# The odd layer of a two-layer encoder: from stages with barriers to one pipeline of 72 tile steps

### What is the reference?

```python
def dsa_attend(q, q_idx, w_idx, q_pos, k, v, k_idx, k_pos, t5_d, n_sel):
    dots = jnp.einsum('bqhe,bke->bqhk', q_idx, k_idx) * (D_IDX ** -0.5)
    score = jnp.einsum('bqh,bqhk->bqk', w_idx * (H_IDX ** -0.5), jax.nn.relu(dots))
    score = jnp.where(chunk_visible(q_pos, k_pos), score, NEG)
    _, sel = lax.top_k(score, n_sel)
    ...
    s = jnp.einsum('bqhd,bqkd->bhqk', q, k_sel) * (q.shape[-1] ** -0.5) + t5_bias(t5_d, s_pos - q_pos[:, None])
    p = jax.nn.softmax(jnp.where(ok[:, None], s, NEG), axis=-1)
    return jnp.einsum('bhqk,bqkd->bqhd', p, v_sel)

def odd_mixer(h, w_in, w_out, sinks, t5_c, t5_d, ...):
    cq, ck, cv, dq, dk, dv, dqi, dki, dw = split_cols(jnp.einsum('btd,dn->btn', h, w_in), ...)
    oc = band_prompt(cq, ck, cv, C_LEFT, c_bias, sinks)      # 128-frame window, sink in the softmax
    od = query_block_map(d_block, (dq, dqi, dw), pos)        # d_block calls dsa_attend
    ...
    mix = jnp.concatenate([oc.reshape(b, t, C_W), od.reshape(b, t, D_W)], -1)
    return jnp.einsum('btn,nd->btd', mix, w_out), new_c, new_d, dki

x = layer_norm(ALPHA * x + mix, g[0], b[0])
```

### What does the change do?

The odd layer becomes one pipeline of 72 steps, a step for each tile of each pair, C first, with no barrier between the indexer, C and D. Scores of step n are followed on TensorE by the transposes and value products of step n - 1. Projections are spread over fixed steps (`OD_JOB_STEPS`); the first six fill the indexer's loop. Keys, values and queries of D pass through a staging buffer. The outputs of the first seven pairs are stored to DRAM ("parked") and loaded into `Xh` and `Xl` when the last projection no longer needs these; then one dense output projection over all 1024 features follows, of 24 jobs of 24 matmuls, and ALPHA times the residual is added in its last step. The selection still counts all seven tiles on VectorE (`ACT_TILES` is empty), one round in each of steps 0 to 31, and two masks in each of steps 32 to 35. The count is now of scores below the trial value.

The plan of steps and banks:

```diff
-STAGES = {"C0": (1, None, None, "C", 0, True), "C1": (1, "C", 0, "C", 1, False), "C2": (1, "C", 1, "C", 2, True),
-          "C3": (1, "C", 2, "C", 3, False), "C4": (1, "C", 3, None, None, False),
-          "D1": (1, None, None, "D", 0, True), "DL": (3, "D", 0, "D", 1, False), "DE": (1, "D", 3, None, None, False)}
-MIXERS = {"C": ["C0", "C1", "C2", "C3", "C4"], "D": ["D1", "DL", "DE"]}
...
+OD_KINDS = "CCCCDDDD"
+OD_LAST = len(OD_KINDS) - 1
+OD_STEPS = TILES * len(OD_KINDS)
+OD_UNITS = [("K", 0), ("C", 0), ("C", 1), ("K", 1), ("C", 2), ("KD", 0), ("C", 3), ("D", 0), ("D", 1), ("D", 2), ("D", 3)]
+OD_HEAD = [(0, 0), (0, 1), (1, 0), (1, 1), (1, 2), (0, 2)]
+OD_JOBS = OD_HEAD + [(u, c) for u in range(2, len(OD_UNITS)) for c in range(3)]
+OD_P = {job: p for p, job in enumerate(OD_JOBS)}
+OD_JOB_STEPS = {2: (6, 7, 8), 3: (10, 11, 12), 4: (15, 16, 17), 5: (19, 20, 21), 6: (24, 25, 26), 7: (28, 30, 32),
+                8: (42, 43, 44), 9: (51, 52, 53), 10: (60, 61, 62)}
+OD_JOB_AT = {n: OD_P[u, c] for u, steps in OD_JOB_STEPS.items() for c, n in enumerate(steps)}
+OD_STAGED = [p for p, (u, c) in enumerate(OD_JOBS) if OD_UNITS[u][0] != "C"]
+OD_SPLIT = [p for p in OD_STAGED if OD_UNITS[OD_JOBS[p][0]][0] != "K"]
+OD_PART = dict(units=len(OD_UNITS) + KB, jobs=len(OD_JOBS) + 3 * KB)
+OD_QUERIES = [OD_UNITS.index((kind, OD_KINDS[:g].count(kind))) for g, kind in enumerate(OD_KINDS)]
+OD_ROWS = {n + 1: ("kv", u, c) for u in (3, 5) for c, n in enumerate(OD_JOB_STEPS[u])}
+OD_CACHE = {OD_JOB_STEPS[3][2] + 2: 1, OD_JOB_STEPS[5][2] + 2: 2}
...
+def select_parts(n):
+    return [n] if n < BITS else range(*{BITS + k: (BITS + 2 * k, min(BITS + 2 * k + 2, SELECT_PARTS)) for k in range(4)}.get(n, (0, 0)))
...
+        def o_score(n, m):
+            if OD_KINDS[n // TILES] == "C":
+                return ps[:, 2 * m + n % 2, :]
+            return ps[:, 2 * m:2 * m + 2, :].rearrange("p a b -> p (a b)")
+        def o_out(n):
+            return ps[:, 6, n % 4 * P:n % 4 * P + P]
+        def o_job_bank(p):
+            return ps[:, 0 if p == len(OD_HEAD) - 1 else 7, :]
```

The DMA queue of the sync engine, parking and reloading:

```diff
+                def park_output(g, k):
+                    sem, n = o_evicted(("o", g, k))
+                    sp.wait_ge(sem, n)
+                    cols = slice(k * 4 * P, min((k + 1) * 4 * P, T))
+                    for half, buf in enumerate(o_output(g, k)):
+                        sp.dma_start(o_park[g, half, :, cols], buf.bitcast(F32)).then_inc(S["o_ost"], 16)
...
+                sp.wait_ge(S["o_ost"], 16 * 6 * OD_LAST)
+                for g in range(OD_LAST):
+                    sp.wait_ge(S["o_res"], 2 + g)
+                    for half, buf in enumerate((Xh, Xl)):
+                        sp.dma_start(buf[:, g, :].bitcast(F32), o_park[g, half]).then_inc(S["o_old"], 16)
+                for u in range(OD_LAST + 8, len(OD_UNITS) + KB):
+                    load_unit(od, u)
```

TensorE:

```diff
+                def job(p, part):
+                    u, c = OD_JOBS[p]
+                    if part.start == 0:
+                        if c == 0:
+                            ready(od, u)
+                        if p:
+                            pe.wait_ge(S["o_kt"], p)
+                    first, n = EV_CHUNKS[c]
+                    for k in part:
+                        mm = three(o_job_bank(p)[:, 0:n], o_unit_slot(u), k, Xh[:, k, first:first + n], Xl[:, k, first:first + n],
+                                   k == 0, k == KB - 1)
+                    if part.stop == KB:
+                        mm.then_inc(S["d_done"], 1)
...
+                for n in range(N_IDX):
+                    index_scores(n)
+                    if n < len(OD_HEAD):
+                        job(n, range(KB))
+                pe.wait_ge(S["relu"], d0("relu", 4 * N_IDX))
+                for c in range(3):
+                    row_transposes(0, c)
+                cache_transposes(0)
+                for n in range(OD_STEPS + 1):
+                    groups = len(od_blocks(n - 1)) if n else 0
+                    if n < OD_STEPS:
+                        score(n, 0)
+                        score(n, 1)
+                    if n in OD_JOB_AT:
+                        job(OD_JOB_AT[n], range(0, KB // 2))
+                    for k in range(min(2, groups)):
+                        prob_transposes(n - 1, k)
+                    if n in OD_JOB_AT:
+                        job(OD_JOB_AT[n], range(KB // 2, KB))
+                    side(n)
+                    for k in range(2, groups):
+                        prob_transposes(n - 1, k)
+                    for k in range(groups):
+                        values(n - 1, k)
+                for k in (1, 2):
+                    output_transposes(OD_LAST, k)
+                pe.wait_ge(S["o_old"], 32 * OD_LAST)
+                for k in range(3):
+                    sem, n = o_evicted(("o", OD_LAST, k))
+                    pe.wait_ge(sem, n)
+                for o in range(3 * KB):
+                    u = len(OD_UNITS) + o // 3
+                    if o % 3 == 0:
+                        ready(od, u)
+                    if o >= 5:
+                        pe.wait_ge(S["o_y"], o - 4)
+                    c = o % 3
+                    for k in range(KB):
+                        mm = three(ps[:, EV_OUT_BANKS[o % 5], 0:CH], o_unit_slot(u), k, Xh[:, k, c * CH:(c + 1) * CH],
+                                   Xl[:, k, c * CH:(c + 1) * CH], k == 0, k == KB - 1)
+                    mm.then_inc(S["d_done"], 1)
```

ScalarE:

```diff
+                for n in range(N_IDX):
+                    index_relu(n)
+                    if n < len(OD_HEAD) - 1:
+                        job_copy(n)
+                        job_high(n)
+                act.wait_ge(S["acc"], d0("acc", 4 * N_IDX))
+                act.wait_ge(S["stores"], d0("stores", 32))
+                token_rows(0, 0)
+                token_rows(0, 1)
+                job_copy(len(OD_HEAD) - 1)
+                job_high(len(OD_HEAD) - 1)
+                token_rows(0, 2)
+                cache_keys(0)
+                for n in range(OD_STEPS + 1):
+                    groups = len(od_blocks(n - 1)) if n else 0
+                    for k in range(min(2, groups)):
+                        prob_rows(n - 1, k)
+                    if n < OD_STEPS:
+                        exps(n)
+                    if n in OD_JOB_AT:
+                        job_copy(OD_JOB_AT[n])
+                    side(n)
+                    for k in range(2, groups):
+                        prob_rows(n - 1, k)
+                    if n in OD_JOB_AT:
+                        job_high(OD_JOB_AT[n])
+                    if n:
+                        output_rows(n - 1)
+                    for part in select_parts(n):
+                        count_below(part)
+                for k in (1, 2):
+                    output_high(OD_LAST, k)
```

VectorE, the selection, a step's other work, and what the layer norm loses:

```diff
                 if part == 0:
                     step(dve.memset(threshold[:, :], -1))
-                    step(dve.memset(trial[:, :], 0))
                     step(dve.memset(n_found[:, :], 0.0))
                     for n, t in enumerate(INDEX_TILES):
                         step(dve.memset(n_sel[:, n:n + 1], float(N_SEL[t])))
+                        step(dve.memset(n_most[:, n:n + 1], most_below(t)))
                     settle()
-                elif part < BITS:
-                    step(dve.tensor_scalar(trial[:, :], threshold[:, :], 1 << (BITS - 1 - part), None, ALU.bitwise_xor))
+                    dve.memset(trial[:, :], 0).then_inc(S["trial"], 1)
+                elif part <= BITS:
+                    dve.wait_ge(S["counted"], len(ACT_TILES) * part)
+                    step(dve.tensor_tensor(enough[:, :], n_found[:, :], n_most[:, :], ALU.is_le))
                     settle()
+                    step(dve.copy_predicated(threshold[:, :], enough[:, :], trial[:, :]))
+                    settle()
+                    if part < BITS:
+                        dve.tensor_scalar(trial[:, :], threshold[:, :], 1 << (BITS - 1 - part), None, ALU.bitwise_xor).then_inc(S["trial"], 1)
                 if part < BITS:
-                    for n, t in enumerate(INDEX_TILES):
+                    dve.wait_ge(S["trial"], part + 1)
+                    for t in DVE_TILES:
+                        n = INDEX_TILES.index(t)
                         nq, _, _, nk, _, _ = tile_spec("D", t)
                         cols = slice(MASK_AT[t], MASK_AT[t] + nk)
                         step(dve.tensor_scalar(sel_mask[0:nq, cols], acc_s[0:nq, cols], trial[0:nq, n:n + 1].bitcast(F32),
-                                               None, ALU.is_ge, ALU.add, accum_out=n_found[0:nq, n:n + 1]))
-                    settle()
-                    step(dve.tensor_tensor(enough[:, :], n_found[:, :], n_sel[:, :], ALU.is_ge))
-                    settle()
-                    step(dve.copy_predicated(threshold[:, :], enough[:, :], trial[:, :]))
+                                               None, ALU.is_lt, ALU.add, accum_out=n_found[0:nq, n:n + 1]))
```

(295 more changed lines are left out.)

987 lines of the change are left out of this document (407 added, 580 removed).

### What does the profiler show before the change?

One profiled execution on the slowest core, in us unless ns is written; L12 is line 12 of the kernel. 1 busy time (PEld: TensorE's weight loads), 2 busy tenths in 40 slices (PEclk: granted clock), 3 DMA queues, 4 the chain that ended last, 5 costly groups with the idle time before them and its releaser, 6 DMA issues.

```text
span 3188.7 us, 47584 instructions
## 1 busy us (share of the span) xinstructions
PE 2968.2 (93%) x17994; PEld 2783.2 (87%) x18097; DVE 1422.7 (45%) x3335; ACT 931.5 (29%) x2279; POOL 772.9 (24%) x403
## 2 busy tenths in 40 slices
PE   7999999989999999999867787999989999999997
PEld 6999999979999999998646565788879999999995
DVE  3666544143222333224498987444562333222224
ACT  3777766131000000002522232444440000000014
POOL 2000002223333333432011111112023333433330
PEclk9999999999999999999876665999999999999998
DMA  5122122201111111110000010110011111111111
GB/s 145 49 80 62 55 59 87 74 28 47 47 46 42 44 46 39 48 51 17 12 19 17 18 31 1 28 29 28 7 32 44 44 46 39 48 51 43 42 33 55
DMA packets 209707, 138.13 MB, mean 43 GB/s; under 512 B 28082, under 2 KB 189554, under 8 KB 209586
## 3 DMA queue, kind: packets, MB, share of 16 engines
q1 hardware_dynamic: 208930, 136.27, 14.4%
q10 hardware_dynamic: 656, 0.26, 0.0%
HBM read 116.77 MB, written 19.71 MB: 43 GB/s over the span
## 4 chain that ended last, share of the span: by engine, by line
PE 79%; DVE 13%; ACT 4%; issue 2%; DMA 0%; POOL 0%; DVEq 0%; ACTq 0%; POOLq 0%
PE ps L1085 22%; PE ps L1087 21%; PE ps L1086 21%; DVE sel_mask L2073 5%; PE ps L1376 3%; PE ps L1197 3%; PE ps L1474 2%; PE ps L1355 1%; DVE Y L2249 1%; PE ps L1109 1%; PE ps L1343 1%; PE ps L1344 1%; DVE yc L2441 1%; DVE Hl L2475 1%; DVE sd L2437 1%
## 5 line engine op out<-in xcount | busy, mean ns | idle before, releaser
L1085 PE MATMUL ps<-Xh,w_hi 128*128 128x352 f32 (+3 forms) x3216 | 1057.6, 329 | 41.7 <-DVE Xl L2446 24.9
L1087 PE MATMUL ps<-Xh,w_lo 128*128 128x352 f32 (+3 forms) x3216 | 1042.7, 324 | 0.0
L1086 PE MATMUL ps<-Xl,w_hi 128*128 128x352 f32 (+3 forms) x3216 | 1042.1, 324 | 0.0
L916 POOL TENSOR_TENSOR w_hi<-w_raw,zero 128x1024 fp32r<-128x1024 f32 x154 | 292.8, 1901 | 1744.8 <-PE ps L1087 1145.7
L1085 PEld LDWEIGHTS ps<-Xh,w_hi 128*128 128x128 f32 (+1 forms) x3216 | 609.8, 190 | 48.3 <-issue 32.1
L1086 PEld LDWEIGHTS ps<-Xl,w_hi 128*128 128x128 f32 (+1 forms) x3216 | 611.0, 190 | 1.0
L1087 PEld LDWEIGHTS ps<-Xh,w_lo 128*128 128x128 f32 (+1 forms) x3216 | 609.3, 189 | 0.5
L2473 DVE TENSOR_TENSOR hid_f<-ps,gate_s 128x352 f32<-128x352 f32 x132 | 69.2, 524 | 770.6 <-PE ps L1087 770.6
L918 POOL TENSOR_TENSOR w_lo<-w_raw,w_hi 128x1024 fp32r<-128x1024 f32 x154 | 375.0, 2435 | 12.1
L1085 PE MATMUL ps<-Hh,w_hi 128*128 128x352 f32 x1056 | 343.5, 325 | 9.7 <-DVE Hl L2475 9.7
L1087 PE MATMUL ps<-Hh,w_lo 128*128 128x352 f32 x1056 | 341.2, 323 | 0.0
(11 more groups left out here) (231 smaller groups left out, 3667.3 us busy)
## 6 DMA issues: line engine op xcount, KB each, us to landing
w_raw<-in_w_ffn_in_dram SPq DMA_DIRECT2D x176, 256.0 KB, 3.1
w_raw<-in_w_ffn_out_dram SPq DMA_DIRECT2D x88, 256.0 KB, 2.8
w_raw<-in_w_in_even_dram SPq DMA_DIRECT2D x48, 256.0 KB, 3.3
w_raw<-in_w_in_odd_dram SPq DMA_DIRECT2D x26, 256.0 KB, 3.5
x_in<-in_x_prompt_dram SPq DMA_DIRECT2D x8, 512.0 KB, 9.1
w_raw<-in_w_out_even_dram SPq DMA_DIRECT2D x16, 256.0 KB, 3.2
w_raw<-in_w_out_odd_dram SPq DMA_DIRECT2D x16, 256.0 KB, 3.2
out_dram<-Y SPq DMA_DIRECT2D x8, 512.0 KB, 2.7
```

Source lines behind the costliest of these rows:

```text
L916: pool.tensor_tensor(view(WH[w][:, :]), raw, zeros, ALU.add).then_inc(S["w_split"], 1)
L1085: pe.matmul(out, wh, hi, start=first, stop=False)
L1086: pe.matmul(out, wh, lo, start=False, stop=False)
L1087: return pe.matmul(out, wl, hi, start=False, stop=last)
```

### What were the times without the change?

| what | before |
|---|---|
| time, median of three runs (lowest, highest) | 3189.05 us (3184.92, 3191.52) |
| span of the profiled execution, and that execution's own time | 3188.7 us; of its time there is no record beside the span, so the span stands for it |
| TensorE matmul busy | 2968.2 us, 93% |
| VectorE busy | 1422.7 us, 45% |
| ScalarE busy | 931.5 us, 29% |
| GpSimd busy | 772.9 us, 24% |
| mean granted TensorE clock | 0.944 |
| chain that ended last | TensorE 79%, VectorE 13%, ScalarE 4%, issue 2% |

### What happened to the run time?

Faster: a run takes 0.83% less time than it did.

The changed kernel takes 3160.41 us (median of four runs, 3160.17 to 3165.07) against 3187.2 us of the kernel before (median of four; one more run than the 3189.05 us above): ratio 0.9917, 95% interval 0.9903 to 0.9931. It is faster by 27 us, under 1% but clear of the spread, about half of the 51 us that were forecast, and inside the range.

A forecast was written before the change was run, and what follows sets the result against it. The prediction took VectorE to bound C and TensorE to bound D in the odd layer's 784 of 3189 us. C -70, D +13 and indexer +6 sum to -51 us: 3138 us, between 3095 and 3175.

The forecast's parts named there:

- C would fall from 401 to 330 us: C with the selection: 32 rounds 282 us, seven masks some 40, four more tiles 9; about 330 us, 70 less.
- a step as one counting round and one tile, 8.8 us at most: In C: a 6.62 us round plus a tile at most 2.2 us, with scores running a step ahead.
- D would grow from 317 to 330 us: D, bounded by TensorE: -23 us projections out, +46 us output projection in; 318 us of work, 330 with waits, 13 more.
- The indexer would grow from 66 to 72 us: Indexer: six projection jobs, 23 us of TensorE, go in its gaps; 72 us, 6 more.
- The step that failed: Indexer: 23 us of TensorE projection jobs placed in its gaps were to lengthen it by 6 us.
- The rival that TensorE's clock sets C's pace: C and D: clock near 0.5, 18 projection jobs outlast rounds by 4 us, D waits; some 70 us back, 3205 us; slower 0.07.

### Why was the prediction right in its direction and half wrong in its size?

**The main cause.** The kernel became faster because VectorE was rid of work in C, where it sets the time. The old narrow output projections had VectorE add 24 partial products into Y after each pair of heads, 96 in C, and one dense projection at the end adds only once for each output block. With 96 additions of the same length put back on VectorE in C, the kernel took 3214.99 us, 55 us above the changed kernel's 3160.41 and 0.8% above the kernel before, which took 3189.59 us when run beside it. All else in the change, taken together, thus costs about 25 us, if the additions cost as much where they stood before. The stretches of the profile agree: C is 68 us shorter, 13 more than these 55, and the layer starts 4 us earlier, while the indexer is 28 us longer and D 13.5.

**C would fall from 401 to 330 us: right, 333 us.** The forecast took a step as one counting round and one tile, 8.8 us at most. Steps with nothing else on VectorE took 7.88 us, so a tile cost 1.3 us and not up to 2.2. Those with side work (low halves of outputs and keys with the wait for them, or small operations held up by GpSimd), which the forecast did not price, took 9 to 12.3 us, and the mean was 9.16 us. That the sum came out within 4 us is in part luck: a tile that was priced too high made up for side work that was left out. VectorE's busy time in C fell by 46 us (352 to 306) and its idle time by 22 us (49 to 27). The first part is the additions: they were busy for 46.6 us in C. The second part, from scores that are ready and rounds that stand in every step, was not tried by itself.

**D would grow from 317 to 330 us: right, 330.5 us.** Two projections moved out of D and half of the output projection moved in, at 40 us for 252 matmuls: 318 us of TensorE were forecast and 315 measured. Parking and reloading the outputs added nothing that shows: the dense projection begins after a wait of 1.2 us, and TensorE is busy for 315 of the 330 us.

**The indexer would grow from 66 to 72 us because the six head projections fit into its gaps: wrong, 94 us.** This is the term that halved the gain. The step that failed took the gaps on trust: it let 17 of the 23 us of projections vanish in them. In the 66 us before, TensorE is busy for 54, so 12 us were free for 23 us of projections, and 4 of the 12 lay ahead of the loop over the tiles (24.9 us busy of 29.3). Even these were not used: after the change TensorE is busy for 81 of 94 us, 27 more than before, and idle for 13. With the projections moved from between the indexer's tiles to behind them, VectorE stood idle for 27 us in one piece and the kernel took 3157.04 us, not told apart from 3160.41: the projections are paid for in either place. With four counting rounds put into that wait as well, the kernel took 3142.73 us, 18 us less than the changed kernel. The kernel before had it so: VectorE counted six rounds while TensorE projected. The change tied each round to a step, and the first step needs those projections. VectorE's rows show the same 28 us: its first accumulation of index scores came 5 us sooner after the start of the stretch (30.7 us and not 35.8); the accumulations took 29 us longer from first to last (58.5 us and not 29.5), for the waits and because GpSimd held the last three for 5.5 us (below); and the first round, which now stands behind the first tile's scores, began 4.6 us after the last of them and not 0.5. What the hold by GpSimd costs the kernel was not tried by itself.

**The rival that TensorE's clock sets C's pace: wrong.** It had TensorE near a granted clock of 0.5 in C, each projection there outlasting the counting round beside it by 4 us, and D's tiles waiting for exponentials. The granted clock in C was 0.69, as before the change (0.67), a mean between its two levels of 1.2 and 2.4 GHz. But with 51 us of counting taken off VectorE, and the matmuls left as they were, the kernel fell by 52 us to 3108.77 us. A step with a projection beside its round took the same 7.88 us as one without, and D took 330.5 us where 330 were forecast. In C, where TensorE waits, its low clock cost nothing that shows.

### What carries over to other kernels?

Before work is put "into the gaps" of a stage, subtract that engine's busy time from the stage in the row that is already at hand: here 12 us were free for 23 us of work, and none of it was hidden. When rounds of independent work are tied to the steps of a pipeline, the time in which the first step is made ready has no such work in it; start it ahead of the first step. And count what a restructuring takes off the engine that sets the stage's time: 96 additions of 0.52 us were worth more than the whole measured gain.

### What did the runs show of the hardware?

Short VectorE operations with two inputs in SBUF were held until a GpSimd operation beside them ended. In the kernel after, an operation of 128 x 7 that otherwise takes 0.14 us took 2.31 us beside a weight split (GpSimd making the low half of a block of weights), and ended with it. GpSimd first, then VectorE (start us, us):

```profile
1691.34 2.35 POOL L1000 TENSOR_TENSOR w_lo<-w_raw,w_hi 128x1024 fp32r<-128x1024 f32 x1
```

```profile
1633.37 0.14 DVE L2093 TENSOR_TENSOR enough<-n_found,n_most 128x7 int32<-128x7 f32 x1
...
1691.39 2.31 DVE L2093 TENSOR_TENSOR enough<-n_found,n_most 128x7 int32<-128x7 f32 x1
...
1613.75 7.87 DVE L2493 SCALAR_TENSOR_TENSOR acc_s<-rel_s,iw_tm,acc_s 32x544 f32<-32x544 f32 x3
```

The three accumulations at 1613.75 took 7.87 us beside the operations of two weight splits; where the splits came later (with the head projections moved behind the indexer's tiles) the same three took 2.39 us. It is not only operations with two tensors: in the kernel before, a `tensor_scalar` of 128 x 7 numbers and a constant took 2.26 us beside a split that lasted from 1609.83 to 1612.24, and 0.17 us without one.

```profile
1610.02 2.26 DVE L2067 TENSOR_SCALAR trial<-threshold 128x7 int32<-128x7 int32 x1
...
1618.73 0.17 DVE L2067 TENSOR_SCALAR trial<-threshold 128x7 int32<-128x7 int32 x1
```

The counting operations, a `tensor_scalar` that also writes its sum, were not held: over 1024 columns they took 1.27 us beside a split as well, and their mean was 0.916 us in both kernels. The Trainium skill, page "SBUF — State Buffer", section "Who interferes with whom", says that a VectorE instruction with two SBUF inputs contends with a GpSimd instruction that reads SBUF, and that one with at most one SBUF input contends only in the modes that use both ports, which `tensor_scalar` can enter, but not in the form that also writes its sum. The trace agrees on the first point with 2.31 us against 0.14 us and on the last with 1.27 us in either case; which mode the `tensor_scalar` of 2.26 us ran in, no row shows.
